# Moving small VectorE work of a state-space scan to ScalarE, and its read-out to one PSUM bank

## The edit

ScalarE instead of VectorE copies the last states out of each scan tile (`states`), one slot after the scan's last part. ScalarE instead of VectorE also fills the columns of other batches' new keys with the mask's value (`no_new`), one slot after the transpose of a batch's probabilities, or ahead of the first batch. The read-out goes to bank 5 in all four groups (before: bank 7 in two of them), and is run at the end of the slot after the scan's last part, ahead of the scores, instead of in the middle of the slot after that. The slots in which a batch's probabilities are turned weigh 10 in the dealing of scan parts; before, they weighed 12 or 19 (or 0, where the slot had none).

```diff
+        TURN_SLOTS = [first + TURN for first in START_OF]
-        SCAN_TIME = [0 if s % U_IN == U_IN - 2 else 10 if s < SCAN1 else 12 if s < SCAN2 else 19 for s in range(SCAN_END)]
+        SCAN_TIME = [0 if s % U_IN == U_IN - 2 else 10 if s in TURN_SLOTS else 10 if s < SCAN1 else 12 if s < SCAN2 else 19 for s in range(SCAN_END)]
...
-        def y_bank(it):
-
-            return 7 if it in (1, 2) else 5
...
-                if scan_slot(i, 4) + 2 == s and i % 4 == 3:
-                    middle.append((y_bank(i // 4), ("y", i // 4)))
+                if scan_slot(i, 4) + 1 == s and i % 4 == 3:
+                    end.append((5, ("y", i // 4)))
...
+            def states(i):
+
+                act.wait_ge(S["ssm_h"], i + 1)
+                act.activation(ho[:, :, i, :], hbs[i % 4][:, :, SEQ - 1:NT:DEC_SEQ], ACT.Copy).then_inc(S["state_done"], 1)
...
+            def no_new(b):
+
+                if b:
+                    act.wait_ge(S["p_turned"], b)
+                else:
+                    act.wait_ge(S["mask_in"], 32)
+                    act.wait_ge(S["early_done"], 1)
+                for q, at in ((slice(32, 64), 32) if b < 4 else (slice(0, 32), 0), (slice(64, P), 0)):
+                    never = mask_new[q, at:at + 32].rearrange("p (a n) -> p a n", a=1).to_broadcast([q.stop - q.start, 4, 32])
+                    act.activation(sall[q, :, KQ:KW], never, ACT.Copy).then_inc(S["no_new"], 1)
...
             def exponent(b, groups):
                 act.wait_ge(S["s_bias"], 4 * b + 4)
+                act.wait_ge(S["no_new"], 2 * b + 2)
...
+                if s == START_OF[0] - 3:
+                    no_new(0)
+                for b in batches(s, TURN + 1):
+                    if b + 1 < DEC_BATCH:
+                        no_new(b + 1)
...
+                    if scan_slot(i, 4) + 1 == s:
+                        states(i)
...
-                dve.wait_ge(S["p_turned"], b + 1)
-                if b < DEC_BATCH - 1:
-                    no_new((slice(32, 64), slice(64, P)) if b + 1 < 4 else (slice(0, 32), slice(64, P)))
...
                     if i >= 4:
                         dve.wait_ge(S["c_done"], i // 4 * 4)
+                        dve.wait_ge(S["state_done"], i - 3)
...
-                    v.tensor_copy(ho[:, :, i, :], h[:, :, SEQ - 1:NT:DEC_SEQ]).then_inc(S["state_done"], 1)
...
-                fill(y_bank(i // 4), "y", i // 4)
+                fill(5, "y", i // 4)
...
-                for i in range(3, ST, 4):
-                    if scan_slot(i, 4) + 2 == s:
-                        read_out(i)
...
                         turn_output(b)
+                for i in range(3, ST, 4):
+                    if scan_slot(i, 4) + 1 == s:
+                        read_out(i)
```

More of the change, by code:

```diff
@@ L347, in build @@
         den_ready den_turned sin_ready sin_done bt_ready bt_done bt_moved c_ready early_done keep_ready
-        q_zero q_ready k_used s_masked s_max s_spread s_top s_bias p_exp p_turned new_masked vn_zero
+        q_zero q_ready k_used s_masked s_max no_new s_spread s_top s_bias p_exp p_turned new_masked vn_zero
         p_sums s_sum s_inv v_used vn_done vn_moved
@@ L1112, in maxima @@
                 v.tensor_reduce(sbias[0:32, 4:8], quads[0:32].rearrange("p j g -> p g j"), AX.X, ALU.max).then_inc(S["s_top"], 1)
-            def no_new(quadrants):
-                for q in quadrants:
-                    step(v.memset(sall[q, :, KQ:KW], NEG))
             def turn_probabilities(b):
@@ L1193, in scan_output @@
                 dve.wait_ge(S["c_done"], 4 * it + 4)
-                v.scalar_tensor_tensor(out=z[:, ZU + it, :], in0=z[:, ZU + it, :], scalar=vec[:, V_D + it:V_D + it + 1], in1=ps[:, y_bank(it), 0:NT],
+                v.scalar_tensor_tensor(out=z[:, ZU + it, :], in0=z[:, ZU + it, :], scalar=vec[:, V_D + it:V_D + it + 1], in1=ps[:, 5, 0:NT],
                                        op0=ALU.mult, op1=ALU.add).then_inc(S["y_acc"], 1)
@@ L1359, in _ @@
                     v.tensor_tensor(sqa[:, 0, sample], sqa[:, 1, sample], sqa[:, 0, sample], ALU.add).then_inc(S["sq_added"], 1)
-                if s == START_OF[0] - 3:
-                    dve.wait_ge(S["early_done"], 1)
-                    no_new((slice(32, 64), slice(64, P)))
                 for b in batches(s, 4):
@@ L1763, in read_out @@
                         q = slice(32 * (j % 4), 32 * (j % 4) + 32)
-                        last = t_.matmul(ps[q, y_bank(i // 4), 0:NT], cmat[:, plane, j, :], h[:, plane], start=(plane == 0), stop=(plane == 1),
+                        last = t_.matmul(ps[q, 5, 0:NT], cmat[:, plane, j, :], h[:, plane], start=(plane == 0), stop=(plane == 1),
                                          tile_position=(0, 32 * (j % 4)))
```

## The computation

```python
z = rmsnorm(x, g_mix_norm) @ w_in
q, k, v, u, h, gb, gc = split(z)
o_att = attend(q, k, v)                                   # samples: softmax over cache and new keys
x_re, x_im = einsum(u, bb_re), einsum(u, bb_im)           # 32 groups x 64 complex states
h_re, h_im = associative_scan(...)                        # h[t] = a * h[t-1] + x[t]
y = einsum(h_re, c_re) - einsum(h_im, c_im) + ssm_d * u   # then gelu and a gate
mixed = concat(norm(o_att), norm(y_ssm), norm(y_conv))
x = x + mixed @ w_out
x = x + (silu(xn @ w_gate) * (xn @ w_up)) @ w_down
# last states h_re[:, -1], h_im[:, -1] are outputs too
```

## Baseline

| | |
|---|---|
| median of 3 runs | 1514.79 us (1514.79 to 1515.89) |
| the profiled execution | 1514.19 us |
| its span | 1512.4 us, granted clock 0.998 |
| TensorE (PE) busy | 1484.1 us, 98% |
| VectorE (DVE) busy | 841.8 us, 56% |
| ScalarE (ACT) busy | 609.1 us, 40% |
| chain that ended last | PE 82%, DVE 11%, ACT 3%, POOL 2%, issue 2% |

### Profiler output for the unedited kernel

The page is one execution under the profiler, slowest core; times in us unless marked ns, Lnnn a source line. Parts: engine busy times, 40 slices in busy tenths (PEclk is TensorE's granted clock), DMA queues, the critical chain, the costliest instruction groups (busy, mean ns, idle before and its releaser), DMA issues.

```text
span 1512.4 us, 27919 instructions
## 1 busy us (share of the span) xinstructions
PE 1484.1 (98%) x11367; PEld 1418.4 (94%) x11367; DVE 841.8 (56%) x1093; ACT 609.1 (40%) x947; POOL 218.7 (14%) x317
## 2 busy tenths in 40 slices
PE   9999999999999999999999999999999999999997
PEld 9999777878777999999999999999999999999997
DVE  7669899974577677444445445445444433343334
ACT  6333444547556353333333333333333333334332
POOL 7864244400630000000000000000000000000100
PEclk9999999999999999999999999999999999999999
DMA  7556798999897444444444444444444444444442
GB/s 269 182 169 217 277 373 321 352 386 370 310 337 282 156 152 143 151 153 150 144 150 153 149 144 150 153 147 145 151 152 147 147 152 153 146 149 153 147 151 106
DMA packets 93270, 296.39 MB, mean 196 GB/s; under 512 B 9728, under 2 KB 11008, under 8 KB 92800
## 3 DMA queue, kind: packets, MB, share of 16 engines
q1 hardware_dynamic: 92608, 294.10, 57.4%
q10 hardware_dynamic: 576, 1.08, 0.2%
HBM read 289.06 MB, written 5.43 MB: 195 GB/s over the span
## 4 chain that ended last, share of the span: by engine, by line
PE 82%; DVE 11%; ACT 3%; POOL 2%; issue 2%; DMA 0%; DVEq 0%; ACTq 0%
PE ps L2096 20%; PE ps L2094 20%; PE ps L2095 20%; PE ps L1940 3%; DVE wlo L1061 3%; PE ps L1978 2%; PE ps L1984 2%; PE ps L1979 2%; PE ps L1942 2%; PE ps L1787 1%; PE ps L1793 1%; PE ps L2047 1%; PE ps L2045 1%; PE ps L2046 1%; DVE tm L1150 1%
## 5 line engine op out<-in xcount | busy, mean ns | idle before, releaser
L1417 DVE TENSOR_TENSOR wlo<-raw,whi 128x1024 fp32r<-128x1024 f32 x264 | 325.2, 1232 | 519.9 <-ACT whi L938 519.8
L938 ACT ACTIVATE whi<-raw 128x1024 fp32r<-128x1024 f32 x264 | 279.9, 1060 | 606.2 <-PE ps L2096 601.7
L2096 PE MATMUL ps<-xh,wlo 128*128 128x320 f32 x1400 | 432.6, 309 | 0.0
L2094 PE MATMUL ps<-xh,whi 128*128 128x320 f32 x1400 | 432.6, 309 | 0.0
L2095 PE MATMUL ps<-xl,whi 128*128 128x320 f32 x1400 | 432.6, 309 | 0.0
L2095 PEld LDWEIGHTS ps<-xl,whi 128*128 128x128 f32 x1400 | 262.8, 188 | 0.0
L2096 PEld LDWEIGHTS ps<-xh,wlo 128*128 128x128 f32 x1400 | 262.8, 188 | 0.0
L2094 PEld LDWEIGHTS ps<-xh,whi 128*128 128x128 f32 x1400 | 262.8, 188 | 0.0
L2094 PE MATMUL ps<-hh,whi 128*128 128x320 f32 x696 | 215.1, 309 | 0.0
L2095 PE MATMUL ps<-hl,whi 128*128 128x320 f32 x696 | 215.1, 309 | 0.0
L2096 PE MATMUL ps<-hh,wlo 128*128 128x320 f32 x696 | 215.1, 309 | 0.0
(11 more groups left out here) (336 smaller groups left out, 1832.1 us busy)
## 6 DMA issues: line engine op xcount, KB each, us to landing
raw<-in_w_gu SPq DMA_DIRECT2D x176, 512.0 KB, 3.7
raw<-in_w_dn SPq DMA_DIRECT2D x88, 512.0 KB, 3.7
raw<-in_w_in SPq DMA_DIRECT2D x78, 512.0 KB, 5.2
kv<-in_cv SPq DMA_DIRECT2D x64, 512.0 KB, 6.9
kv<-in_ck SPq DMA_DIRECT2D x32, 768.0 KB, 7.1
kv<-in_ck SPq DMA_DIRECT2D x32, 512.0 KB, 7.2
raw<-in_w_out SPq DMA_DIRECT2D x32, 512.0 KB, 3.8
raw<-in_cv SPq DMA_DIRECT2D x16, 512.0 KB, 8.0
```

The costliest lines, as they stand in the source:

```text
L938: act.activation(whi[:, j % SPL, :], raw[:, j % RAW, :], ACT.Copy).then_inc(S["w_hi"], 1)
L1417: v.tensor_tensor(wlo[:, j % SPL, :], raw[:, j % RAW, :], whi[:, j % SPL, :].bitcast(F32), ALU.subtract) \
L2094: t_.matmul(out, whi[:, slot, w], ah[:, k, :], start=(k == 0), stop=False)
L2096: last = t_.matmul(out, wlo[:, slot, w], ah[:, k, :], start=False, stop=(k == 2 * units - 1))
```

## Timing with the edit

New time over old: 1.0032, so close to no change.

| | before | after |
|---|---|---|
| median, 8 runs each | 1514.86 us (1514.77 to 1515.89) | 1520.04 us (1517.63 to 1521.27) |
| ratio after / before, 95% interval | | 1.0032 [1.0021, 1.0043] |
| span of the profiled execution | 1512.4 us | 1518.1 us |
| VectorE busy | 841.8 us | 835.5 us |
| ScalarE busy | 609.1 us | 615.7 us |

The kernel became 5.2 us slower. VectorE was relieved of 6.3 us and ScalarE took up 6.6 us, as the change intends, and yet the end came later.

A forecast was written before the change was run, and what follows sets the result against it. TensorE and VectorE together bound the time between 100 and 300 us, capping the gain at 10.9 us. Gains of 2.5, 3.6 and 1 less new waits of 2 to 3 leave about 4 us: 1514.8 to 1510.8 us, range 1505.5 to 1516.

The forecast's parts named there:

- The moves to ScalarE: Between 100 and 300 us: about 5 us of VectorE's memsets, waiting and state copies go to ScalarE; about half, 2.5 us, returns.
- The dealing of the scan parts: Moving scan parts out of the turn slots takes perhaps 1 us off the scores' 4.4 us wait for the masking.
- The bank: Read-out and scan output leave bank 7, so the scores' one wait of 3.6 us on the scan output should go.
- The new waits: Costs from bank 5 serving read-out and projection, and from an earlier read-out perhaps waiting for the state: 2 to 3 us.
- the projection's wait for bank 5: Third group, two slots after the scan part: projection must wait for VectorE's scan output, about 2 us by estimate.
- the read-out's own wait for the state: Earlier read-out may itself wait for the scan state; no separate size in the sum, 1.5 us per group in the slower case.
- way to the other side: Read-out waits 1.5 us for scan state in each of four groups, projection 2 us more: 1517 us; slower given 0.17.

## Looking back

### Why the prediction was wrong

The forecast was 1510.8 us, a gain of 4 us; the time was 1520.04 us, a loss of 5.2 us. The main cause is the read-out of the scan, put one place earlier and on one PSUM bank: with it alone put back, the changed kernel took 1512.19 us, 7.85 us less, and on the kernel before it alone made 1515.14 us into 1533.13 us. Most of this lies in one place, the third of its four groups: with that group alone put back the time was 1513.99 us, 6.05 us less.

**The moves to ScalarE, forecast at 2.5 us: right.** The forecast was that the 5 us taken off VectorE come back at about half. The moves alone made 1515.14 us into 1512.18 us, 3.0 us. What ScalarE's added 6.6 us of work cost was not measured apart; the 3.0 us are what is left after it.

**The dealing of the scan parts, forecast at 1 us: its size depends on the rest.** Beside the moves alone it gave nothing (1512.19 us with it, 1512.18 us without). The scores' wait for the masking, which it was to shorten, was 4.4 us before, 2.1 us with the moves alone and 2.7 us with moves and dealing. With the new read-out it gave 7.1 us (1527.14 us without it, 1520.04 us with it): TensorE's waits on the state and on the scan output were 17.8 us without it and 8.8 us with it. Why it takes off just so much was not taken apart.

**The bank, forecast to give 3.6 us: the wait went, the gain did not come.** The scores' wait of 3.6 us on the scan output is gone from the trace. Two units earlier the read-out itself now stands 3.6 us, waiting for the scan's state, because it is asked for before VectorE has finished the scan parts (the state is written at 213.3 us, the read-out starts at 213.35 us). One wait took the other's place: ahead of both and behind both the changed kernel leads the kernel before by the same 1.8 us.

**The new waits, forecast at 2 to 3 us: this is the step that failed.** The forecast gave the projection's wait for bank 5 "about 2 us by estimate", which left at most 1 us of the sum for the read-out's own wait for the state; more of that stood only as a way to the other side. Measured were 3.8 us for the projection and 5.0 us (3.6 us and 1.3 us, in two of the four groups) for the read-out, 8.8 us in all. The projection's wait was too small because VectorE's place in its program was not counted out: the scan output stands behind the scan parts of the slot before, 3.1 us in the trace, and behind the weights' low part before those. At that place the changed kernel lost 6.0 us between two weight units, the 3.8 us of the wait and about 2.2 us by the clock that fell with it; the wait of 1.3 us in the last group cost another 1.3 us. With the third group's read-out put back, the wait and the fall there were gone. The way to the other side, 1517 us, had the right mechanism, though its terms as written (7.1 us of gains, less 6 us and 2 us) come to about 1515.7 us.

**The clock, not forecast at all.** With two long waits the granted clock of TensorE fell from 2.4 to 1.2 GHz, for 3.4 and 6.85 us. With spare matmuls that kept TensorE busy through the same two waits the clock stayed full and the time was 1515.73 us: the falls cost the changed kernel 4.3 us. (Not all of that is the read-out's: with the read-out put back the clock still fell once in the profiled run, for 3.4 us, behind another wait of 2.9 us.) The Trainium skill, in "TensorE: Matmul & The Clock Gate", section "Terms", puts the price of a slowed stretch at its length times the share of the clock that is missing; an estimate by that page, half of 10.25 us, is 5.1 us. The measured 4.3 us is less, and the trace fits that: for 1.9 us of the second stretch TensorE stood still anyway, and half of the other 8.4 us is 4.2 us.

So the 5 us of loss are made up of -3.0 us for the moves, 0.0 us for the dealing beside them, and +7.85 us for the read-out on top, its slower clock included. These sizes hold in this order only: the read-out alone, without moves and dealing, cost 18 us.

### What to carry to other kernels

To ask for a result earlier gains nothing unless its maker has it earlier: count, in the maker's own program, what stands ahead of it, before moving the reader up. One bank for two uses that alternate couples the writer of the next to the reader of the last; here two banks cost one wait of 3.6 us, and one bank with the earlier read-out cost three waits of 8.8 us in all and a slower clock; bank and place were not tried apart. Where TensorE's standstills grow, price the slower clock that can follow as well as the standstill; and time the parts of a change one by one, since here a part worth -3.0 us and one worth +7.85 us came together.

### What the runs showed of the hardware that was not expected

Standstills of the same length differ in what follows. The kernel before has one of 3.62 us at 225.6 us, and the moves alone keep one of 3.6 us; in both the clock stays at 1.00. In the changed kernel one of 3.62 us at 209.7 us is followed by a fall. The windows of the kernel before, around its standstill:

```profile
225.00:227.50 2.50, 0.57 (x4) 0.30 (x3) 2.47 (x3) 1.57 (x2) 0.55 (x1) 1.00 1.03 410
227.50:230.00 2.50, 0.81 (x24) 0.69 (x28) 1.60 (x3) 0.05 (x1) 0.00 (x0) 1.00 0.53 211
230.00:232.50 2.50, 2.50 (x39) 2.09 (x28) 1.92 (x6) 0.00 (x0) 0.00 (x0) 1.00 0.33 84
```

With the read-out put back, a shorter one, 2.94 us up to 216.3 us, was followed by a fall too. The length of a standstill, then, does not decide it alone; what else does was not tried.

Nor does every execution of one kernel fare alike. Only one execution of each kernel was profiled, but for every execution the mean granted clock is known, and the slower ones are those with the lower clock: the changed kernel took 1517.63 us at 0.998 and 1518.99 to 1521.27 us at 0.996 to 0.993; with the moves alone it was 1510.79 and 1510.88 us at 0.998, and 1513.17 to 1513.76 us at 0.996. With TensorE kept busy through the two waits all ten executions lie within 0.8 us, at 0.998 or 0.999. The kernel before is not free of it: the 38 executions timed beside the experiments run from 1513.84 us at 0.998 to 1516.44 us at 0.996. This fits a clock that falls in some executions and not in others; which standstill it followed in each was not recorded.
